# Layer norm of a two-layer decoder trunk: the first token half's variance by ScalarE, the second half's first columns ahead of the first half's scaling

### What does this kernel compute?

```python
def layer_norm(x, g, b):
    mu = jnp.mean(x, axis=-1, keepdims=True)
    xc = x - mu
    var = jnp.mean(xc * xc, axis=-1, keepdims=True)
    return xc * lax.rsqrt(var + LN_EPS) * g + b

for i in range(DEPTH):
    x = layer_norm(alpha * x + 0.5 * swiglu(x, ffn 0 of i), g[i, 0], b[i, 0])
    x = layer_norm(alpha * x + mixer(x),                    g[i, 1], b[i, 1])
    x = layer_norm(alpha * x + 0.5 * swiglu(x, ffn 1 of i), g[i, 2], b[i, 2])
```

### What was edited?

For the first token half the statistics instructions are gone. VectorE's residual sums write their row totals (`sums`) as they go; from them it makes the mean, and the negative mean over 32, which starts ScalarE: `Square` of `xn / 32 - mean / 32` over 1024 columns, with the accumulated total as the variance. VectorE centres meanwhile, into `q_sb` instead of in place, as ScalarE still reads `xn`; it then waits for ScalarE's variance and adds epsilon. Before the first half's scaling, in norms other than 1, VectorE adds up the second token half's first 512 columns and takes their statistics; in norm 1 both column halves of the second token half come after the scaling. ScalarE has the squares in its queue at the start of `channel_major` for norms 1 to 4, before the pool copies for norm 0, and at the end for norm 5. At norm 0 centring also waits for the scaled pool weights, since `q_sb` holds the pool's scale until then.

```diff
+            def squares(n):
+                act.wait_ge(mean_done, n + 1)
+                act.activation(squares_out, xn[:, 0, :], ACT.Square, bias=mv[:, 0, 1:2], scale=1.0 / 32,
+                               accum_out=rstd[:, 0, 0:1]).then_inc(var_done, 1)
...
             def channel_major(e, between=None):
+                if e > 0:
+                    squares(e)
...
                 if f == 0:
+                    squares(0)
                     act.wait_ge(d_scaled, POOL_UNITS)
...
+                if f == 3:
+                    squares(5)
...
-                link(dve.scalar_tensor_tensor(xn[:, t, HALVES[h]], ACC[t][h], coef, xn[:, t, HALVES[h]], ALU.mult, ALU.add))
+                total = {"accum_out": sums[:, h:h + 1]} if t == 0 else {}
+                link(dve.scalar_tensor_tensor(xn[:, t, HALVES[h]], ACC[t][h], coef, xn[:, t, HALVES[h]], ALU.mult, ALU.add, **total))
+
+            def mean(n):
+                for h in range(2):
+                    residual_sum(n, 0, h)
+                dve.tensor_scalar(mv[:, 0, 1:2], sums[:, 0:1], sums[:, 1:2], -1.0 / (32 * D), ALU.add, ALU.mult).then_inc(mean_done, 1)
+                link(dve.tensor_scalar(mv[:, 0, 0:1], sums[:, 0:1], sums[:, 1:2], 1.0 / D, ALU.add, ALU.mult))
+
+            def half_stats(n, h):
+                residual_sum(n, 1, h)
+                link(dve.bn_stats(stats[:, h, :], xn[:, 1, HALVES[h]]))
 
             def variance(n, t):
-                for h in range(2):
-                    residual_sum(n, t, h)
-                    last = dve.bn_stats(stats[:, h, :], xn[:, t, HALVES[h]])
-                    if h == 0:
-                        note(last)
-                link(last)
-                link(dve.bn_aggr(mv[:, t, :], stats[:, :, :].rearrange("p a b -> p (a b)")))
-                dve.tensor_scalar(rstd[:, t, 0:1], mv[:, t, 1:2], EPS / ALPHA ** 2, None, ALU.add).then_inc(stat_done, 1)
+                if t == 0:
+                    dve.wait_ge(var_done, n + 1)
+                    var = rstd[:, 0, 0:1]
+                else:
+                    link(dve.bn_aggr(mv[:, 1, :], stats[:, :, :].rearrange("p a b -> p (a b)")))
+                    var = mv[:, 1, 1:2]
+                dve.tensor_scalar(rstd[:, t, 0:1], var, EPS / ALPHA ** 2, None, ALU.add).then_inc(stat_done, 1)
...
             def layer_norm(n, between=None):
-                for t in range(TT):
-                    variance(n, t)
-                    if t == 1 and between:
-                        between()
-                    centre(n, t)
-                    scale(n, t)
+                mean(n)
+                centre(n, 0)
+                variance(n, 0)
+                if n != 1:
+                    half_stats(n, 0)
+                scale(n, 0)
+                for h in range(n != 1, 2):
+                    half_stats(n, h)
+                variance(n, 1)
+                if between:
+                    between()
+                centre(n, 1)
+                scale(n, 1)
```

More of the change, by code:

```diff
@@ L109, in trunk_kernel @@
         stats = sb("stats", [P, 2, 6])
+        sums = sb("sums", [P, 2])
         mv = sb("mv", [P, 2, 2])
@@ L124, in trunk_kernel @@
         uT = [v.rearrange("p (k s) -> p k s", k=KT) for v in (q_sb[:, :, :].rearrange("p t c -> p (t c)"), kT[:, :, :].rearrange("p g s -> p (g s)"))]
+        centred = q_sb[:, :, :].rearrange("p t c -> p (t c)")
+        squares_out = gu[:, :, :, :].rearrange("p u a s -> p (u a s)")
         pool_s = q_sb[:, :, :].rearrange("p t c -> p (t c)")
@@ L155, in trunk_kernel @@
         acc_done = sem("acc_done")
+        mean_done = sem("mean_done")
+        var_done = sem("var_done")
         stat_done = sem("stat_done")
@@ L955, in centre @@
+            def variance(n, t):
+                if t == 0:
[5 more added lines that the diff above has]
+                dve.tensor_scalar(rstd[:, t, 0:1], var, EPS / ALPHA ** 2, None, ALU.add).then_inc(stat_done, 1)
             def centre(n, t):
                 if t == 0:
+                    if n == 0:
+                        dve.wait_ge(d_scaled, POOL_UNITS)
@@ L958, in centre @@
                     dve.wait_ge(scale_in, 16 * (n + 1))
                 for h in range(2):
[L960 removed]
+                    out_ = centred[:, HALVES[h]] if t == 0 else xn[:, t, HALVES[h]]
+                    dve.scalar_tensor_tensor(out_, xn[:, t, HALVES[h]], mv[:, t, 0:1], ln_scale(n)[:, HALVES[h]],
                                              ALU.subtract, ALU.mult).then_inc(cen_done, 1)
@@ L972, in scale @@
                     dve.wait_ge(cen_done, 4 * n + 2 * t + h + 1)
-                    dve.scalar_tensor_tensor(xn[:, t, HALVES[h]], xn[:, t, HALVES[h]], rstd[:, t, 1:2], ln_offset(n)[:, HALVES[h]],
+                    in_ = centred[:, HALVES[h]] if t == 0 else xn[:, t, HALVES[h]]
+                    dve.scalar_tensor_tensor(xn[:, t, HALVES[h]], in_, rstd[:, t, 1:2], ln_offset(n)[:, HALVES[h]],
                                              ALU.mult, ALU.add).then_inc(xn_done if n < 5 else y_done, 1)
             def layer_norm(n, between=None):
-                for t in range(TT):
-                    variance(n, t)
-                    if t == 1 and between:
-                        between()
-                    centre(n, t)
-                    scale(n, t)
+                mean(n)
[11 more added lines that the diff above has]
+                scale(n, 1)
             def x_lo(e, t):
```

### What does the profiler show before the change?

How to read it: one execution, slowest core, us unless ns; L and a number is a source line. 1 busy time by engine, 2 the same in 40 slices (tenths; PEclk the granted TensorE clock), 3 DMA queues, 4 the chain that set the end, 5 groups by cost and what they waited for, 6 DMA issues and landing times.

```text
span 858.9 us, 12145 instructions
## 1 busy us (share of the span) xinstructions
PE 841.1 (98%) x4484; PEld 711.5 (83%) x4484; DVE 562.8 (66%) x777; ACT 419.3 (49%) x651; POOL 45.8 (5%) x59
## 2 busy tenths in 40 slices
PE   7999999999999999999999999999999999999995
PEld 6888888888888888887888888887766888888885
DVE  2785655669846565668665565669898855655656
ACT  2554454552535455454445454554665544454540
POOL 0060000013000000002000000011001000000000
PEclk9999999999999999999999999999999999999998
DMA  9997555392755655556656556553454565465501
GB/s 277 348 325 243 177 195 178 116 294 101 250 192 180 203 188 195 172 179 228 205 158 229 168 177 206 185 196 123 167 167 154 172 224 196 154 229 168 182 1 49
DMA packets 116142, 162.17 MB, mean 189 GB/s; under 512 B 3936, under 2 KB 97632, under 8 KB 116112
## 3 DMA queue, kind: packets, MB, share of 16 engines
q1 hardware_dynamic: 112656, 152.06, 53.1%
q0 software_dynamic: 2496, 9.44, 3.3%
q10 hardware_dynamic: 960, 0.27, 0.1%
HBM read 160.70 MB, written 1.05 MB: 188 GB/s over the span
## 4 chain that ended last, share of the span: by engine, by line
PE 91%; DVE 4%; SPq 1%; DMA 1%; ACT 1%; issue 1%; POOL 0%; DVEq 0%; ACTq 0%
PE ps L1295 29%; PE ps L1293 17%; PE ps L1226 10%; PE ps L1227 10%; PE ps L1228 10%; PE ps L1292 4%; PE ps L1261 1%; DMA raw_g<-in_ffn_w_up 1%; PE ps L1262 1%; PE ps L1266 1%; PE ps L1092 1%; PE ps L1095 1%; PE ps L1101 1%; SPq L322 1%; PE ps L1328 1%; PE ps L1057 1%
## 5 line engine op out<-in xcount | busy, mean ns | idle before, releaser
L1295 PE MATMUL ps<-xT,g_hi 128*128 128x512 f32 x1064 | 379.3, 396 | 0.0
L1293 PE MATMUL ps<-xT,g_lo 128*128 128x256 f32 x1216 | 314.2, 279 | 0.0
L1293 PEld LDWEIGHTS ps<-xT,g_lo 128*128 128x128 f32 x1216 | 229.2, 188 | 12.5
L860 DVE TENSOR_TENSOR g_lo<-raw_g,g_hi 128x1024 fp32r<-128x1024 f32 x179 | 220.4, 1235 | 24.9 <-ACT g_hi L551 24.9
L1295 PEld LDWEIGHTS ps<-xT,g_hi 128*128 128x128 f32 x1064 | 199.7, 188 | 41.2
L870 DVE TENSOR_TENSOR gu<-ps,gu 128x512 f32<-128x512 f32 x76 | 52.5, 691 | 221.9 <-ACT gu L574 221.9
L551 ACT ACTIVATE g_hi<-raw_g 128x1024 fp32r<-128x1024 f32 x184 | 192.1, 1052 | 5.2 <-DMA raw_g<-in_ffn_w_up 3.6
L574 ACT ACTIVATE gu<-ps 128x512 f32<-128x512 f32 x76 | 45.6, 600 | 273.5 <-PE ps L1295 273.5
L1226 PE MATMUL ps<-d_hi,hT_hi 128*128 128x512 f32 x352 | 137.5, 391 | 0.0
L1227 PE MATMUL ps<-d_lo,hT_hi 128*128 128x512 f32 x352 | 137.0, 389 | 0.0
L1228 PE MATMUL ps<-d_hi,hT_lo 128*128 128x512 f32 x352 | 137.0, 389 | 0.0
(11 more groups left out here) (155 smaller groups left out, 662.0 us busy)
## 6 DMA issues: line engine op xcount, KB each, us to landing
raw_d<-in_ffn_w_down SPq DMA_DIRECT2D x87, 512.0 KB, 4.0
raw_g<-in_ffn_w_gate SPq DMA_DIRECT2D x43, 1024.0 KB, 5.5
raw_g<-in_ffn_w_up SPq DMA_DIRECT2D x43, 1024.0 KB, 7.9
raw_g<-in_attn_w_qkv SPq DMA_DIRECT2D x6, 1024.0 KB, 6.3
raw_d<-in_attn_w_o SPq DMA_DIRECT2D x8, 512.0 KB, 3.8
gb<-in_ln_g POOLq DMA_DIRECT2D x5, 512.0 KB, 3.9
gb<-in_ln_b POOLq DMA_DIRECT2D x4, 512.0 KB, 5.8
xn<-in_x SPq DMA_DIRECT2D x2, 512.0 KB, 6.1
```

What stands on the lines that cost most here:

```text
L860: dve.tensor_tensor(g_half(g_lo, g_slot(f, u), half), src(G, half), g_half(g_hi, g_slot(f, u), half).bitcast(f32), ALU.subtract).then_inc( ...
L1293: last = pe.matmul(bank[:, S:2 * S], w_lo, xT_hi[:, k, :], start=False, stop=False)
L1295: last = pe.matmul(bank, w_hi, xT[:, k, :, :], start=False, stop=k == KT - 1)
```

### How fast was the old version?

| | before |
|---|---|
| median of 3 runs | 860.23 us (860.13 to 860.37) |
| the profiled execution | 860.7 us |
| its span, first to last instruction | 858.9 us |
| TensorE matmul busy | 841.1 us (98%) |
| VectorE busy | 562.8 us (66%) |
| ScalarE busy | 419.3 us (49%) |
| GpSimd busy | 45.8 us (5%) |
| mean granted TensorE clock | 0.997 |

### What did the forecast say?

TensorE bounds the kernel (nine tenths of the chain); norms cost only at seams where it waits for normed rows. 0.76 + 0.4 + 2 x 0.83 + 0.56 - 0.48 = +2.9 us: 863.6 profiled, median 863.1; range 861.2 to 866.2.

### Did it help?

Change in run time: +0.41%.

The changed kernel takes 863.62 us (median, 863.19 to 864.03), the kernel before 860.25 us beside it on the same chip (859.54 to 860.57). The ratio is 1.0041, with a 95% interval of 1.0029 to 1.0052: slower by 3.4 us, where 2.9 were forecast. The profiled execution has a span of 862.1 us, 3.2 more than before; the mean granted clock is 0.997 in both.

The account below looks back on a forecast made before the run.

Parts of the forecast that it names:

- Removed and put in its place: First half: statistics and aggregate (0.73 + 0.24) give way to accumulation (0.09) and two one-column operations; centring starts at 1.07.
- The half-rate rival: VectorE's sum with a total runs at half speed, 1.22 instead of 0.69: 3.0 us more, 866.1; chance 0.10.
- The squares: ScalarE's squares start at 1.02, cost 1.24 and are seen at 2.30; centring hides them by 0.09.
- that rival: Squares need another function table, 1.28 us per load ahead of each: some 870; chance 0.03.
- The second half's sum and statistics ahead: On VectorE between variance and scaling: first half's scaling starts at 3.92 instead of 3.09, +0.83 us.
- The second half: Its variance comes at 6.94 instead of 7.43, 0.48 earlier; nothing won at seams, only at the tail.
- The rival in which TensorE waits for the second half: The 0.48 gain counts at norms 2, 3, 4 and the tail: -1.9, 858.3, faster; chance 0.05.
- Norm 1's step: Behind the pool mixer, squares queue on ScalarE behind four copies of pooled rows: +0.4 us, bounds 0 and 0.9.
- Norm 0's second half: GpSimd's weight split moves back 0.83, so this half keeps its old time instead of gaining; TensorE doesn't wait for it.
- norm 4: Second sum waits for TensorE instead of VectorE, at 659.62; transposes at 664.34 instead of 663.78: +0.56 us.
- norms 0, 2 and 3: Seams where TensorE waits for the first half's scaling: +0.76 us at norm 0, +0.83 each at norms 2 and 3.
- the slack of 0.05 read at norm 2: First half's first scaled columns at 396.20, against TensorE's last down matmul out of the way at 396.25.

Follow-up runs that it names:

- a_behind: The changed kernel, but in all norms the second half's sums and statistics come behind the first half's scaling; 862.44 us, ratio 1.0026.
- m_short_split: The changed kernel, with GpSimd's weight split beside norm 4 cut to 4 of its 8 slices; 863.21 us, ratio 1.0039.
- e_no_link: The changed kernel, but VectorE doesn't wait for its own first sum before it waits for TensorE's second; 863.16 us, ratio 1.0039.
- h_both_ahead: The changed kernel, with both sums and statistics of the second half ahead of the first half's scaling, norm 1 unchanged; 873.47 us, ratio 1.0162.

### Why was the prediction right, and where it missed?

The sign, the mechanism and the size held: the statistics left the first half's path, the squares were hidden, and scaling was held up by the second half's work queued ahead of it. One thing the runs say more plainly: of the 0.85 by which scaling comes later behind the sum at norm 2, 0.62 is that work (3.94 against 3.32 in a_behind), and 0.23 stays with nothing ahead, as VectorE then waits for GpSimd's power. So taking the statistics off the path saved nothing at a seam by itself; the prediction has the power's result at 3.23 at the earliest, later than the old scaling at 3.09, and doesn't draw this from it. By its steps:

1. *Removed and put in its place.* The sum with a total takes 0.69, as without one, and the next operation follows 0.73 behind it; the accumulator's read, 0.08, fits between. The accumulation costs 0, the lower bound, not the 0.09 taken. The one-column operations were under-sized: 0.13 and 0.24, not 0.07 and 0.18. The two misses all but cancel: centring at 1.10, forecast 1.07. The half-rate rival falls. The Trainium skill's rule on it (Vector Engine (DVE) Microarchitecture Reference, Points that are easy to get wrong) is for two SBUF sources; here one is PSUM, and no run shows a total over two SBUF sources.
2. *The squares.* 1.16 and a read of 0.18, done 0.2 before VectorE comes back to them; the forecast cover was 0.09. No table load stands ahead of them (there are 3 in the whole program, as before), so that rival falls too. They are hidden at norms 0, 2, 3, 4 and 5.
3. *The second half's sum and statistics ahead.* Scaling at 3.94, forecast 3.92. This is the term that carries the result, and it was dosed: with nothing ahead 3.32, the sum alone 3.43, sum and statistics 3.94, both pairs 5.54.
4. *The second half.* Its variance comes 400.40 - 393.44 = 6.96 behind the sum (forecast 6.94, before 7.43), and TensorE gains nothing by it: at norm 2 the transposes start at 405.17, 2.18 behind that half's scaling at 402.99, where it was 0.86. At the tail the last scaling comes 5.16 - 4.78 = 0.38 closer to TensorE's last matmul, and the end 0.42; the forecast was 0.48. The rival in which TensorE waits for the second half falls. Norm 2's second half after:

```profile
400.40 0.15 DVE L981 TENSOR_SCALAR rstd<-mv 128x1 f32<-128x1 f32 x1
...
402.99 1.41 DVE L1005 SCALAR_TENSOR_TENSOR xn<-xn,rstd,gb 128x512 f32<-128x512 f32 x2
...
405.17 1.03 PE L1367 MATMUL ps<-cst,xn 128*128 128x128 f32 x8
```

Norm 1's step held, with its cause (its working has the squares over at 209.29, where its own terms give 208.13 + 1.24 = 209.37). Norm 0's second half gained nothing. GpSimd's split moved back to 199.00, 5.44 behind the sum where it was 4.58, as the step said, and the half's scaling starts 8.93 behind the sum, where it was 8.82. But it isn't the power behind the split, over at 202.33, that comes last. It is centring: begun under the last 0.75 of the split, it takes 1.97 instead of 1.41 and is over at 202.58.

```profile
199.00 2.36 POOL L389 TENSOR_TENSOR g_lo<-raw_g,g_hi 128x1024 fp32r<-128x1024 f32 x1 [2.20 <-DVE xn L1005]
...
200.61 1.97 DVE L991 SCALAR_TENSOR_TENSOR xn<-xn,mv,gb 128x512 f32<-128x512 f32 x2
```

The sum missed by 0.6 (3.5 against 2.9):

- norm 4, +0.29: 0.20 of it is centring slowed by GpSimd's split (m_short_split); of the rest, 0.07 is the sum's later start (0.10 behind its matmul at 662.00, where the forecast took 0.03). The prediction placed centring there by norm 2's time and didn't look at what GpSimd does then.
- norms 0, 2 and 3, +0.17, +0.10 and +0.11 in the first halves: some 0.07 of each is the sum's later start (e_no_link); the prediction took that start for fixed by TensorE's matmuls alone. At norm 0 another 0.07 is that the consumer stays 0.15 behind the first columns, where the prediction let it close up to 0.08. And the slack of 0.05 read at norm 2 was none: from scaling to transposes it was 0.80 before and is 0.81 after, so the whole delay passes on.
- norm 1, norm 3's second half and the tail, together -0.07.

The median came 0.5 above the 863.1 forecast.

### What carries over to other kernels?

Ask of each instruction that is moved ahead of a handover whether the next engine needs it; if not, the price is what of its duration doesn't fit in a time in which the queue must wait anyway (here GpSimd's 0.56 us: a sum all but fits, and of a sum with statistics, 1.46, some 0.62 is paid). Ask the same of work that is taken away: what it covered may show in its place, as GpSimd's power did here. When work is taken off a path, what follows moves forward into other company: look up what the neighbouring engines do at its new time, not only how long it took at the old one. The place to try such a change first is the end of the program, where no later engine gives the gain back.

### What did the runs show of the hardware?

The longest case of the first point, from h_both_ahead at norm 0, under a GpSimd split from 199.52 to 201.87:

```profile
199.67 3.42 DVE L991 SCALAR_TENSOR_TENSOR xn<-xn,mv,gb 128x512 f32<-128x512 f32 x2
```

- In these rows, of a GpSimd instruction and a VectorE operation with both inputs from SBUF, the one that starts later loses. Centring takes 1.41 with no split beside it. Begun 0.41, 0.48, 0.75 and 2.20 before the end of a GpSimd weight split, it takes 1.62, 1.70, 1.97 and 3.42 (the changed kernel and e_no_link at norm 4, the changed kernel and h_both_ahead at norm 0): longer by the overlap less 0.2, while the splits keep their 2.35 to 2.40. At norm 4 m_short_split shows it by taking the split away; the other cases are read from rows. The other way round, GpSimd's power takes 0.55 to 0.57 beside an idle VectorE or an operation that reads PSUM, and 0.98 to 1.02 when it starts under centring or scaling; centring keeps its 1.41 beside it at norm 2 of the kernel before. The Trainium skill, GPSIMD Engine Reference, 1. Specifications, says that the two share SBUF interfaces and contend when the VectorE instruction has two SBUF inputs; these rows agree.
- The granted clock fell behind two of the four gaps of 2.38 to 2.47 us in h_both_ahead (norms 2 and 4, not 0 and 3), and behind none of 0.8 to 1.0 in the changed kernel. Why at two of four is open.
- A sum starts 0.07 later when the instruction ahead of it is waited for on the spot, though that wait is met long before TensorE's matmul ends. The runs show that it goes with the wait, not how it comes about.
